# Cross-attention of a two-layer encoder step: cached keys transposed before the units, the sample as a seventeenth unit, the output product by k-tile, and feature transposes in four PSUM banks

## The chip, the core and the metric

The kernel runs on one core of a Trainium2 chip. The metric is device time in microseconds (us), the median of repeated runs.
## What is computed

Two transformer-like layers run for two request groups: 512 prompt tokens and 32 sample tokens, handled side by side as 544 columns. Each layer has three mixing branches (FoX attention, latent attention called MLA, and a gated recurrence called HGRN), then cross-attention into 256 memory tokens, then an MLP. The part at hand, cut from the reference:

```python
def attend(q, k, v, bias, mask, scale):
    s = jnp.einsum('bthd,bshd->bhts', q, k).astype(jnp.float32) * scale
    p = jax.nn.softmax(s, axis=-1).astype(v.dtype)
    return jnp.einsum('bhts,bshd->bthd', p, v)

# in trunk_layer, after the three mixing branches
h = rmsnorm(x, g_norm[2])
qx = (h @ w_xq).reshape(B, T, X_HEADS, X_DIM)          # 4 heads of 128
ox = attend(qx, mem_k, mem_v, None, None, X_DIM ** -0.5).reshape(B, T, X_HEADS * X_DIM)
x = x + rmsnorm(ox @ w_xo, g_norm[3])

# prompt group: keys and values come from this step's memory tokens
mk = (mem_prompt @ w_mem_k[l]).reshape(Bp, N_MEM, X_HEADS, X_DIM)
# sample group: they come from a cache
x, st = layer(x, pos_s, past, cache_mem_k[l], cache_mem_v[l], l)
```

## The kernel before

Every wide product (`gemm`) is done in three passes for precision: the weights and the activations are split into a high and a low part, and high by high, high by low and low by high are added up in PSUM (lines 800 to 802). POOL splits each block of weights (lines 734 and 736) after SyncE has loaded it. Activations lie feature-major, 128 features on the partitions and 544 tokens in the columns.

The order of the work on each engine is written out by hand. Eight PSUM banks are shared: two pairs, G0 and G1, for products and for transposed probabilities, and four single banks A0, A1, T and O. `plan_layer` lists every use of every bank in order. PE may fill a bank again only when the reader of its last content has released it (`bank_free`), and `emptied` waits until a named content has been read.

Cross-attention (kind `"x"`) is a pipeline over 16 units, four blocks of 128 prompt tokens times four heads. At step i PE makes the scores of unit i (L1316, banks A0, A1, T in turn), transposes the probabilities of unit i-2 (L903, "PT"), and multiplies those of unit i-3 with the values (L942, bank O, one fill of it for the four heads of a block). DVE takes each row's maximum (L1954, L1957), ACT the exponential (L1373) and the copy of the transposed probabilities (L1487). DVE divides a block's output by the row sums into `xo_tok` (L1941, L1942, `outputs`).

The 32 sample tokens attend to cached keys, which arrive token-major and are transposed on PE (tile `xsK`, L903) into `xsKT`. Before the change that happens at steps 4 and 8 of the pipeline, in the G banks (`PREPARED`). The sample's scores (L1329, four heads in four groups of 32 partitions) come after the last unit, followed by maximum, exponential and scaling into `xsP` (L1971 to L1981, L1373), the transposes of `xsP` (L957), and the product with cached values (L1336). In the MLA and FoX sections a sample is handled in the same style.

`to_features` then transposes a branch's token-major outputs back (16 transposes, L903 on `xo_tok`, `fo_tok` or `mo_tok`): four transposes fill a bank, ACT rounds the bank to the high part `r_hi` (L1539), and DVE subtracts to get the low part `r_lo` (L1990) and releases the bank. Before the change the four features use O, T, O, T. In FoX and MLA one product for a gate (`gate_product`, operand `h_hi`) stands behind the transposes and before the first product that reads `r_hi`. In cross-attention there is none: the output product `xo` (L800 with operand `r_hi`) follows, and it waits for the last feature before it starts.

Of the kernel before, what the change touches and what calls it, by code (L numbers as in the profile page):

```python
# [28 lines left out]
P = 128  # L29
# [139 lines left out]
def split_buffers():  # L169
# [22 lines left out]
    "x": {4: ("xs", "KT", 0), 8: ("xs", "KT", 1)},  # L192
# [4 lines left out]
END_BANKS = ("T", "O", "A0", "A1")  # L197

# [6 lines left out]
def plan_layer(t, count, layer):  # L205
# [26 lines left out]
    def attention(kind, heads):  # L232
        n = TB * heads
        gate((kind, -1))
        for i in range(n + 3):
# [4 lines left out]
            if i >= 3 and (i - 3) % heads == 0:  # L240
                t.add("O", (kind, "O", (i - 3) // heads), heads)
            if i in PREPARED[kind]:
                gemm(PREPARED[kind][i])
# [96 lines left out]
    gemm(*[("xq", n) for n in range(4)])  # L340
    attention("x", X_HEADS)
    sample("xs", ("A0",), 1)
# [28 lines left out]
def hybrid_encoder(nc, A, O):  # L371

    with ExitStack() as ctx:
# [272 lines left out]

        def keys(kind, qb):
# [135 lines left out]
        def gemm(pe, name, hi, lo, cols=(0, NT), wait_h=None, wait_r=None):  # L783
# [138 lines left out]
        def attention(pe, kind, scores, values, dv, prepare):  # L922
# [370 lines left out]
        def pe_layer(pe):  # L1293
# [17 lines left out]
            xq = S["xq"]  # L1311
            emptied(pe, ("memv", "tok", 1)), emptied(pe, ("memv", "tok", 0))
# [5 lines left out]
            def cached_memory(name):  # L1318
                j = name[2]
                if j == 0:  # L1320
                    pe.wait_ge(DMA["xsc"], since(DMA["xsc"], 32))
                transposes(pe, name, [(S["xsK"][:, b, P * (2 * j + f):P * (2 * j + f) + P], 256 * f + P * b)
                                      for f in range(2) for b in range(MB)])
# [1289 lines left out]
```

## Time and profile before

| | |
|---|---|
| runs shown | 2681.39, 2684.69, 2682.97 us; median 2682.97 us |
| profiled execution | 2684.98 us, its span 2683.0 us |
| mean granted TensorE clock | 0.974 |
| PE / DVE / ACT / POOL busy | 2551.6 / 1078.9 / 724.4 / 1212.7 us |
| chain that ended last, shares | PE 83%, DVE 9%, ACT 4%, issue 3%, DMA 1%, POOL 1% |

Busy times are of matmuls whose ends are modelled, so that a busy PE need not be a PE at its peak. A group of instructions carries the idle time of its engine just before it and what ended that idle time. A timeline row gives a start, a duration, and in brackets the idle time before it with its releaser; neighbouring instructions of one kind are merged into one row with a count.

### The profile page before, as it was taken

To read this page: it belongs to the slowest core of one execution; us is meant where nothing else is said; L and a number is where in the kernel's file an instruction comes from. 1 tells how busy PE (TensorE), PEld (TensorE's weight loads), DVE (VectorE), ACT (ScalarE), POOL (GpSimd) and SP (SyncE) were. 2 spreads that over 40 slices of the span, in tenths; PEclk is the share of its full clock that TensorE was granted. 3 is DMA by queue.
4 is the path that set the end of the run, shared out by engine and by line. 5 is a ranking of instruction groups with operands and counts; after the bars stand their busy time and mean duration, and the time that the engine had idled before them with its cause. 6 is when DMAs were issued, how large, how long until landed. Compare 5 with 4: busy or idle time off the path is not lost.

```text
span 2683.0 us, 43622 instructions
## 1 busy us (share of the span) xinstructions
PE 2551.6 (95%) x18694; PEld 2382.5 (89%) x18694; DVE 1078.9 (40%) x1747; ACT 724.4 (27%) x1696; POOL 1212.7 (45%) x700
## 2 busy tenths in 40 slices
PE   8999999998899899999999999999988998999998
PEld 7878976997799799999998789679978988999998
DVE  6442223377644341221383321324786344311224
ACT  2053123134423430010122522331253135210112
POOL 4412521564465255565553034216554741655653
PEclk9999999999999999999999999899999999999999
DMA  5403410230143123333234133103302430332232
GB/s 174 132 21 92 115 50 9 80 91 24 50 154 93 45 77 89 88 87 87 79 112 128 36 90 90 43 17 88 81 25 87 130 101 17 95 87 87 87 87 73
DMA packets 354537, 214.61 MB, mean 80 GB/s; under 512 B 22317, under 2 KB 347241, under 8 KB 353705
## 3 DMA queue, kind: packets, MB, share of 16 engines
q1 hardware_dynamic: 320488, 179.73, 23.5%
q10 hardware_dynamic: 33856, 32.10, 3.8%
q8 instruction: 148, 2.42, 0.4%
q14 instruction: 45, 0.36, 0.0%
HBM read 196.09 MB, written 15.71 MB: 79 GB/s over the span
## 4 chain that ended last, share of the span: by engine, by line
PE 83%; DVE 9%; ACT 4%; issue 3%; DMA 1%; POOL 1%; SPq 0%; ACTq 0%; DVEq 0%; POOLq 0%
PE psum L802 20%; PE psum L800 20%; PE psum L801 19%; PE psum L903 2%; PE psum L942 2%; PE psum L812 1%; PE psum L1227 1%; PE psum L1115 1%; PE psum L1038 1%; PE psum L846 1%; DVE square_sum_and_rs L2210 1%; PE psum L848 1%; PE psum L847 1%; PE psum L829 1%; PE psum L831 1%
## 5 line engine op out<-in xcount | busy, mean ns | idle before, releaser
L734 POOL CAST w_hi<-w_raw 128x1024 fp32r<-128x1024 f32 x313 | 338.3, 1081 | 1312.3 <-PE psum L802 1124.3
L736 POOL TENSOR_TENSOR w_lo<-w_raw,w_hi 128x1024 fp32r<-128x1024 f32 x313 | 793.1, 2534 | 25.1
L800 PE MATMUL psum<-h_hi,w_hi 128*128 128x272 f32 x2656 | 772.8, 291 | 6.5 <-POOL w_lo L736 3.5
L802 PE MATMUL psum<-h_hi,w_lo 128*128 128x272 f32 x2656 | 771.0, 290 | 0.0
L801 PE MATMUL psum<-h_lo,w_hi 128*128 128x272 f32 x2656 | 766.2, 288 | 0.0
L800 PEld LDWEIGHTS psum<-h_hi,w_hi 128*128 128x128 f32 x2656 | 502.6, 189 | 10.6 <-issue 5.6
L801 PEld LDWEIGHTS psum<-h_lo,w_hi 128*128 128x128 f32 x2656 | 503.0, 189 | 0.7 <-issue 0.5
L802 PEld LDWEIGHTS psum<-h_hi,w_lo 128*128 128x128 f32 x2656 | 501.6, 189 | 0.0
L800 PE MATMUL psum<-r_hi,w_hi 128*128 128x272 f32 x1584 | 459.8, 290 | 9.0 <-DVE hE L2304 3.3
L802 PE MATMUL psum<-r_hi,w_lo 128*128 128x272 f32 x1584 | 461.3, 291 | 0.0
L801 PE MATMUL psum<-r_lo,w_hi 128*128 128x272 f32 x1584 | 457.5, 289 | 0.0
L800 PEld LDWEIGHTS psum<-r_hi,w_hi 128*128 128x128 f32 x1584 | 300.2, 190 | 11.4 <-DVE r_lo L1990 3.6
L801 PEld LDWEIGHTS psum<-r_lo,w_hi 128*128 128x128 f32 x1584 | 301.0, 190 | 0.0
L802 PEld LDWEIGHTS psum<-r_hi,w_lo 128*128 128x128 f32 x1584 | 300.6, 190 | 0.0
L1834 ACT ACTIVATE t<-t 128x544 f32<-128x544 f32 x64 | 42.2, 659 | 580.1 <-DVE t L2361 580.1
L2361 DVE SCALAR_TENSOR_TENSOR t<-psum,square_sum_and_rs 128x544 f32<-128x544 f32 (+1 forms) x66 | 46.5, 707 | 283.4 <-PE psum L802 269.5
L2003 DVE TENSOR_SCALAR x<-psum 128x544 f32<-128x544 f32 (+1 forms) x56 | 35.1, 637 | 278.3 <-PE psum L802 278.3
L2377 DVE TENSOR_TENSOR U<-U,psum 128x544 f32<-128x544 f32 x44 | 31.7, 721 | 205.5 <-PE psum L802 177.5
L747 POOL TENSOR_TENSOR hE<-hf 128x544 f32<-128x544 f32 (+1 forms) x52 | 57.4, 1104 | 100.6 <-DVE square_sum_and_rs L2210 100.6
L1227 PE MATMUL psum<-gate_exp,square_sum_and_rs 128*128 128x128 f32 x448 | 68.5, 300 | 29.8 <-DVE square_sum_and_rs L2210 29.8
L1373 ACT ACTIVATE gate_exp<-psum,negmax 128x256 f32<-128x256 f32 (+3 forms) x128 | 66.0, 516 | 99.5 <-DVE negmax L1954 50.9
L1227 PEld LDWEIGHTS psum<-gate_exp,square_sum_and_rs 128*128 128x128 f32 x448 | 59.0, 205 | 36.3 <-issue 31.5
(407 smaller groups left out, 3964.2 us busy)
## 6 DMA issues: line engine op xcount, KB each, us to landing
w_raw<-in_w_in SPq DMA_DIRECT2D x116, 512.0 KB, 3.8
w_raw<-in_w_up SPq DMA_DIRECT2D x64, 512.0 KB, 4.0
w_raw<-in_w_down SPq DMA_DIRECT2D x64, 512.0 KB, 4.0
w_raw<-in_w_branch SPq DMA_DIRECT2D x24, 512.0 KB, 3.4
w_raw<-in_w_out SPq DMA_DIRECT2D x16, 512.0 KB, 4.1
x_kept<-x SPq DMA_DIRECT2D x2, 2176.0 KB, 10.6
x<-x_kept SPq DMA_DIRECT2D x2, 2176.0 KB, 9.0
fKc<-in_cache_fox_k ACTq DMA_DIRECT2D x4, 1024.0 KB, 8.1
```

The source lines that it names most:

```text
L734: nc.gpsimd.tensor_copy(high, raw[:, at % RAW, :]).then_inc(high_split, 1)
L736: nc.gpsimd.tensor_tensor(low, raw[:, at % RAW, :], high.bitcast(F32), ALU.subtract).then_inc(weights_split, 1)
L747: eng.tensor_tensor(e, w, w[:, :, half - 1:half].to_broadcast(list(e.shape)), ALU.subtract) \
L800: pe.matmul(dst, whi[:, k, :], hi[:, k, c0:c1], start=k == 0, stop=False)
L801: pe.matmul(dst, whi[:, k, :], lo[:, k, c0:c1], start=False, stop=False)
L802: last = pe.matmul(dst, wlo[:, k, :], hi[:, k, c0:c1], start=False, stop=k == kt - 1)
L903: last = pe.transpose(bank[0:cols, at:at + rows], tile, ident[0:rows, 0:rows])
L942: last = pe.matmul(dst[:, h * dv:(h + 1) * dv], PT[:, u % 2, b * P:(b + 1) * P], values(b, h), start=b == 0, stop=b == nb - 1)
L1227: last = pe.matmul(G[:, 0, P * tb:P * tb + P], k[:, P * tb:P * tb + P], q[:, P * tb:P * tb + P], start=True, stop=True)
L1373: return nc.scalar.activation(out, in_, ACT.Exp, **kw)
L1834: nc.scalar.activation(S["t2"][:, m % 2, :], S["t1"][:, m % 2, :], ACT.Square)
L2361: V.scalar_tensor_tensor(like(t1[:, c], src), src, 0.0, like(rs[:, c], src), ALU.max, ALU.mult).then_inc(empty_sem(part), 1)
```

## The change

1. The cached keys are transposed before the first unit, into the banks O and T, and ACT copies them before its first unit. The G banks and steps 4 and 8 are free of them.
2. The sample's scores are made at step 16 of the pipeline, in bank A1, as if they were a seventeenth unit; DVE takes their maximum and does the whole sample before the last block's `outputs`, and ACT takes their exponential between its copies for units 14 and 15.
3. The first `xo` product goes by k-tile and waits for feature k only when it comes to it.
4. `to_features` uses the banks T, O, A0, A1 for its four features, in FoX, MLA and cross-attention alike.

```diff
-    "x": {4: ("xs", "KT", 0), 8: ("xs", "KT", 1)},
+    "x": {},
...
+X_SAMPLE_BANK = SCORE_BANKS[TB * X_HEADS % 3]
...
+            if kind == "x" and i == n:
+                t.add(X_SAMPLE_BANK, ("xs", "S", "one"))
...
     def to_features(kind):
         for f in range(4):
-            tr((kind, "feat", f))
+            t.add(END_BANKS[f], (kind, "feat", f))
         gate((kind, "feat"))
...
     gemm(*[("xq", n) for n in range(4)])
+    t.add("O", ("xs", "KT", 0)), t.add("T", ("xs", "KT", 1))
     attention("x", X_HEADS)
-    sample("xs", ("A0",), 1)
+    tr(("xs", "PT", 0))
+    t.add("A0", ("xs", "PV"))
     to_features("x")
...
-            if wait_h is not None or wait_r is not None:
+            if wait_h is not None or wait_r is not None or wait_of is not None:
                 order = [(k, a) for k in range(kt) for a in range(len(parts))]
             for k, a in order:
                 c0, c1 = parts[a]
                 if a == 0 and wait_h is not None:
                     pe.wait_ge(h_lo_ready, since(h_lo_ready, wait_h + k + 1))
+                if a == 0 and wait_of is not None:
+                    wait_of(k)
...
+                if i == len(units) and sample_scores is not None:
+                    sample_scores()
...
+            pe.wait_ge(DMA["xsc"], since(DMA["xsc"], 32))
+            for j in range(2):
+                transposes(pe, ("xs", "KT", j), [(S["xsK"][:, b, P * (2 * j + f):P * (2 * j + f) + P], 256 * f + P * b)
+                                                 for f in range(2) for b in range(MB)])
             emptied(pe, ("memv", "tok", 1)), emptied(pe, ("memv", "tok", 0))
             emptied(pe, ("xq", 3)), emptied(pe, (("xq", 2), 1)), emptied(pe, ("xq", 1)), emptied(pe, ("xq", 0))
 
...
-            attention(pe, "x", scores, lambda b, h: S["mv_tok"][:, b, P * h:P * h + P], X_DIM, cached_memory)
-            emptied(pe, ("xs", "KT", 0)), emptied(pe, ("xs", "KT", 1))
-            dst = bank_free(pe, ("xs", "S", "A0"))
-            for j in range(4):
-                last = pe.matmul(dst[32 * j:32 * j + 32, 0:N_MEM], xq[:, j, SEQ:NT], S["xsKT"][:, j, :],
-                                 start=True, stop=True)
-            last.then_inc(fill_sem(("xs", "S", "A0")), 1)
+            def sample_scores():
+                emptied(pe, ("xs", "KT", 0)), emptied(pe, ("xs", "KT", 1))
+                dst = bank_free(pe, ("xs", "S", "one"))
+                for j in range(4):
+                    last = pe.matmul(dst[32 * j:32 * j + 32, 0:N_MEM], xq[:, j, SEQ:NT], S["xsKT"][:, j, :],
+                                     start=True, stop=True)
+                last.then_inc(fill_sem(("xs", "S", "one")), 1)
+
+            attention(pe, "x", scores, lambda b, h: S["mv_tok"][:, b, P * h:P * h + P], X_DIM, None, sample_scores)
             sample_transposes(pe, "xs", N_MEM)
...
             to_features(pe, "x")
-            emptied(pe, ("x", "feat", 3))
             for n in range(TAIL[5]):
-                gemm(pe, ("xo", n), r_hi, r_lo)
+                gemm(pe, ("xo", n), r_hi, r_lo, wait_of=(lambda k: emptied(pe, ("x", "feat", k))) if n == 0 else None)
             tail(pe, 5, r_hi, r_lo)
...
+                    if kind == "x" and i == len(units):
+                        sample_exp(act, "xs", N_MEM)
                     if i - 1 in PREPARED[kind]:
                         keep_prepared(act, PREPARED[kind][i - 1])
...
+            def sample(act, kind, n_keys, o_out, prepared=()):
+                PTs = SBUF_P[kind][1]
+                if kind != "xs":
+                    sample_exp(act, kind, n_keys)
                 for name in prepared:
                     keep_prepared(act, name)
...
+                keep_prepared(act, ("xs", "KT", 0)), keep_prepared(act, ("xs", "KT", 1))
                 attention(act, "x")
                 sample(act, "xs", N_MEM, S["xoS"][:, :, :])
...
                     if h == 2 and qb:
                         outputs(qb - 1)
+                if kind == "x":
+                    sample(v, "xs", N_MEM, False)
                 outputs(TB - 1)
```

PE at the start of cross-attention, before: behind the last product of `xq` (L802) stand the scores of units 0 to 2 (`mkT` is the prompt's keys), then the first transposed probabilities (`gate_exp`).

```order
L802 MATMUL psum<-h_hi,w_lo 128x272
L1316 MATMUL psum<-mkT,xq 128x256 [waits emptied_G1,emptied_O,emptied_G0,emptied_A0,emptied_T]
L1316 MATMUL psum<-mkT,xq 128x256 [waits emptied_A1]
L1316 MATMUL psum<-mkT,xq 128x256 [waits emptied_T]
L903 MATMUL psum<-constants,gate_exp 128x128 [waits emptied_G1,emptied_A0]
L903 MATMUL psum<-constants,gate_exp 128x128
L1316 MATMUL psum<-mkT,xq 128x256 [waits emptied_A0]
```

The same place after the change:

```order
L815 MATMUL psum<-h_hi,w_lo 128x272
L916 MATMUL psum<-constants,xsK 128x128 [waits emptied_O,dma_xsc]
L916 MATMUL psum<-constants,xsK 128x128 x3
L916 MATMUL psum<-constants,xsK 128x128 [waits emptied_T]
L916 MATMUL psum<-constants,xsK 128x128 x3
L1335 MATMUL psum<-mkT,xq 128x256 [waits emptied_G1,emptied_O,emptied_G0,emptied_A0,emptied_T]
L1335 MATMUL psum<-mkT,xq 128x256 [waits emptied_A1]
L1335 MATMUL psum<-mkT,xq 128x256 [waits emptied_T]
L916 MATMUL psum<-constants,gate_exp 128x128 [waits emptied_G1,emptied_A0]
```

The eight transposes of the cached keys (`xsK`) now stand between the last `xq` product and the wait for its scaled result (the wait with `emptied_G1` and others); the third score waits for T, which the second group of these transposes fills.

PE at the end of cross-attention, before: the last units' transposes and products, then the sample's scores (`xsKT`), its transposed probabilities (`xsP`) and its product (`xsV`).

```order
L942 MATMUL psum<-mv_tok,square_sum_and_rs 128x128 [waits emptied_G0]
L942 MATMUL psum<-mv_tok,square_sum_and_rs 128x128
L903 MATMUL psum<-constants,gate_exp 128x128 [waits emptied_G0,emptied_A0]
L903 MATMUL psum<-constants,gate_exp 128x128
L942 MATMUL psum<-mv_tok,square_sum_and_rs 128x128 [waits emptied_G1]
L942 MATMUL psum<-mv_tok,square_sum_and_rs 128x128
L942 MATMUL psum<-mv_tok,square_sum_and_rs 128x128 [waits emptied_G0]
L942 MATMUL psum<-mv_tok,square_sum_and_rs 128x128
L1329 MATMUL psum<-xsKT,xq 32x256 [waits emptied_A0,emptied_G1,emptied_G0]
L1329 MATMUL psum<-xsKT,xq 32x256 x3
L957 MATMUL psum<-constants,xsP 128x128 [waits emptied_T,sample_probs]
```

The same place after:

```order
L1341 MATMUL psum<-xsKT,xq 32x256 [waits emptied_A1,emptied_T,emptied_O]
L1341 MATMUL psum<-xsKT,xq 32x256 x3
L916 MATMUL psum<-constants,gate_exp 128x128 [waits emptied_G1,emptied_T]
L916 MATMUL psum<-constants,gate_exp 128x128
L957 MATMUL psum<-mv_tok,square_sum_and_rs 128x128 [waits emptied_G0]
L957 MATMUL psum<-mv_tok,square_sum_and_rs 128x128
L916 MATMUL psum<-constants,gate_exp 128x128 [waits emptied_G0,emptied_A0]
L916 MATMUL psum<-constants,gate_exp 128x128
L957 MATMUL psum<-mv_tok,square_sum_and_rs 128x128 [waits emptied_G1]
L957 MATMUL psum<-mv_tok,square_sum_and_rs 128x128
L957 MATMUL psum<-mv_tok,square_sum_and_rs 128x128 [waits emptied_G0]
L957 MATMUL psum<-mv_tok,square_sum_and_rs 128x128
```

The sample's scores moved ahead of the last two units' transposes and the last three units' products; the wait for `sample_probs` stands where it stood, behind the last unit.

DVE at the same place, before (`negmax` is a maximum, `xo_tok` a block's output, `xsP` the sample's probabilities):

```order
L1954 TENSOR_REDUCE negmax<-psum 128x1 [waits filled_A0]
L1957 TENSOR_SCALAR negmax<-negmax 128x1 [waits vector_chain]
L1941 RECIPROCAL row_inv<-row_sum 128x4 [waits filled_O]
L1942 TENSOR_TENSOR xo_tok<-psum,row_inv 128x512 [waits vector_chain]
L1971 TENSOR_REDUCE negmax<-psum 128x1 [waits filled_A0]
L1974 TENSOR_SCALAR negmax<-negmax 128x1 [waits vector_chain]
L1978 TENSOR_REDUCE row_inv<-row_sum 128x1 [waits emptied_A0]
L1979 RECIPROCAL row_inv<-row_inv 128x1 [waits vector_chain]
L1981 TENSOR_SCALAR xsP<-xsP,row_inv 128x256 [waits vector_chain]
```

and after:

```order
L1976 TENSOR_REDUCE negmax<-psum 128x1 [waits filled_A0]
L1979 TENSOR_SCALAR negmax<-negmax 128x1 [waits vector_chain]
L1995 TENSOR_REDUCE negmax<-psum 128x1 [waits filled_A1]
L1998 TENSOR_SCALAR negmax<-negmax 128x1 [waits vector_chain]
L2002 TENSOR_REDUCE row_inv<-row_sum 128x1 [waits emptied_A1]
L2003 RECIPROCAL row_inv<-row_inv 128x1 [waits vector_chain]
L2005 TENSOR_SCALAR xsP<-xsP,row_inv 128x256 [waits vector_chain]
L1963 RECIPROCAL row_inv<-row_sum 128x4 [waits filled_O]
L1964 TENSOR_TENSOR xo_tok<-psum,row_inv 128x512 [waits vector_chain]
```

The last block's `xo_tok` moved behind the sample; the sample's sum waits for ACT's exponential (`emptied_A1`), and `xo_tok` is queued behind that wait.

## Rows read from the trace of the kernel before

**Rows 1.** The page: busy time by engine, and a group with the idle time before it.
```profile
PE 2551.6 (95%) x18694; PEld 2382.5 (89%) x18694; DVE 1078.9 (40%) x1747; ACT 724.4 (27%) x1696; POOL 1212.7 (45%) x700
...
L734 POOL CAST w_hi<-w_raw 128x1024 fp32r<-128x1024 f32 x313 | 338.3, 1081 | 1312.3 <-PE psum L802 1124.3
```

**Rows 2.** Waits of PE, both layers: line, releaser, us in total, times, longest.
```profile
PE psum L903 <- DVE r_lo L1990: 7.8, 6, 1.9
...
PE psum L957 <- DVE xsP L1981: 4.6, 2, 2.3
...
PE psum L903 <- ACT xsKT L1475: 3.1, 4, 0.8
```

**Rows 3.** PE in time order, cross-attention of layer 0: start, duration, what.
```profile
877.33 1.53 PE L1316 MATMUL psum<-mkT,xq 128*128 128x256 f32 x6 [0.97 <-issue]
...
880.75 0.60 PE L1316 MATMUL psum<-mkT,xq 128*128 128x256 f32 x2
...
881.85 0.60 PE L903 MATMUL psum<-constants,xsK 128*128 128x128 f32 x4
882.29 0.60 PE L1316 MATMUL psum<-mkT,xq 128*128 128x256 f32 x2
...
887.22 0.60 PE L1316 MATMUL psum<-mkT,xq 128*128 128x256 f32 x2
...
893.68 0.60 PE L1316 MATMUL psum<-mkT,xq 128*128 128x256 f32 x2
...
898.75 0.38 PE L903 MATMUL psum<-constants,gate_exp 128*128 128x128 f32 x2
...
900.90 0.64 PE L1329 MATMUL psum<-xsKT,xq 128*32 128x256 f32 x8
903.86 0.44 PE L957 MATMUL psum<-constants,xsP 128*128 128x128 f32 x2 [2.32 <-DVE xsP L1981]
904.75 2.04 PE L1336 MATMUL psum<-xsPT,xsV 128*128 128x32 f32 x16 [0.46 <-ACT xsPT L1518]
906.61 1.95 PE L903 MATMUL psum<-constants,xo_tok 128*128 128x128 f32 x8
909.17 1.97 PE L903 MATMUL psum<-constants,xo_tok 128*128 128x128 f32 x8 [0.62 <-DVE r_lo L1990]
912.54 0.59 PE L800 MATMUL psum<-r_hi,w_hi 128*128 128x272 f32 x1 [1.40 <-DVE r_lo L1990]
```

**Rows 4.** DVE in time order, the sample's maximum and two feature steps.
```profile
901.83 0.41 DVE L1971 TENSOR_REDUCE negmax<-psum 128x1 f32<-128x256 f32 x1
...
908.43 1.48 DVE L1990 TENSOR_TENSOR r_lo<-psum,r_hi 128x512 fp32r<-128x512 f32 x2 [0.67 <-ACT r_hi L1539]
```

**Rows 5.** Stretches: length, busy (instructions) by engine, granted clock, DMA.
```profile
254.50:260.00 5.50, 4.27 (x35) 3.86 (x34) 3.86 (x6) 2.24 (x4) 3.40 (x2) 1.00 0.10 17
...
471.00:473.00 2.00, 2.00 (x11) 2.00 (x9) 1.38 (x2) 1.70 (x4) 0.00 (x0) 0.50 0.35 118
...
877.00:900.00 23.00, 19.39 (x131) 16.36 (x132) 11.51 (x39) 15.23 (x50) 3.24 (x2) 1.00 0.15 47
...
912.50:916.50 4.00, 3.96 (x17) 3.96 (x18) 0.00 (x0) 0.00 (x0) 0.00 (x0) 0.50 0.00 0
917.00:921.00 4.00, 4.00 (x34) 4.00 (x33) 0.00 (x0) 1.38 (x3) 0.15 (x1) 1.00 0.02 4
```

**Rows 6.** PE, feature transposes of FoX in layer 0 and the product behind them.
```profile
254.51 1.03 PE L903 MATMUL psum<-constants,fo_tok 128*128 128x128 f32 x8
...
257.78 0.37 PE L800 MATMUL psum<-h_hi,w_hi 128*128 128x272 f32 x1
```

**Rows 7.** The same in MLA of layer 0.
```profile
466.65 1.07 PE L903 MATMUL psum<-constants,mo_tok 128*128 128x128 f32 x8
...
471.26 0.57 PE L800 MATMUL psum<-h_hi,w_hi 128*128 128x272 f32 x1
```

**Rows 8.** Issue of the load of cached keys: count, issue ns, first and last start.
```profile
L681 ACTq DMA_DIRECT2D xsK<-in_cache_mem_k x2: 488/488/489, 740.8 to 2065.5; - x2
```

More of the change, by code:

```diff
@@ L645, in hybrid_encoder, with sample_parts, sample_scores_of @@
                   "mlas": (S["msP"], S["msPT"]), "xs": (S["xsP"], S["xsPT"])}
+        def sample_parts(kind):
+            return [(kind, "S", b) for b in (("one",) if kind == "xs" else ("A0", "A1", "T"))]
+        def sample_scores_of(kind):
+            return BANK[X_SAMPLE_BANK] if kind == "xs" else SCORES
         def keys(kind, qb):
@@ L920, in tokens, with attention @@
                 last.then_inc(fill_sem((kind, "tok", tb)), 1)
-        def attention(pe, kind, scores, values, dv, prepare):
+        def attention(pe, kind, scores, values, dv, prepare, sample_scores=None):
             units = prompt_units(HEADS[kind])
@@ L1499, in attention, with sample_exp @@
                             sigmoids(act, *GATES[at])
-            def sample(act, kind, n_keys, o_out, prepared=()):
-                Ps, PTs = SBUF_P[kind]
+            def sample_exp(act, kind, n_keys):
+                Ps = SBUF_P[kind][0]
                 act.wait_ge(row_max, since(row_max, RMAX[kind] + 1))
+                scores = sample_scores_of(kind)
                 for j, c0 in enumerate(range(0, n_keys, 512)):
                     c1 = min(c0 + 512, n_keys)
-                    name = (kind, "S", ("A0", "A1", "T")[j])
-                    exp(Ps[:, c0:c1], SCORES[:, c0:c1], bias=negmax[:, 63:64], scale=SCALE[kind],
+                    name = sample_parts(kind)[j]
+                    exp(Ps[:, c0:c1], scores[:, c0:c1], bias=negmax[:, 63:64], scale=SCALE[kind],
                         accum_out=rsum[:, 60 + j:61 + j]).then_inc(empty_sem(name), 1)
+            def sample(act, kind, n_keys, o_out, prepared=()):
+                PTs = SBUF_P[kind][1]
+                if kind != "xs":
+                    sample_exp(act, kind, n_keys)
                 for name in prepared:
@@ L1961, in attention @@
                         outputs(qb - 1)
+                if kind == "x":
+                    sample(v, "xs", N_MEM, False)
                 outputs(TB - 1)
             def sample(v, kind, n_keys, masked):
-                banks = ("A0", "A1", "T")[:-(-n_keys // 512)]
-                for b in banks:
-                    filled(v, (kind, "S", b))
+                parts, scores = sample_parts(kind), sample_scores_of(kind)
+                for part in parts:
+                    filled(v, part)
                 if masked:
@@ L1970, in sample @@
                     step(v, V.tensor_tensor(new, new, cst[:, K_SAMPLE:K_SAMPLE + DEC_SEQ], ALU.add))
-                ins = V.tensor_reduce(negmax[:, 63:64], SCORES[:, 0:n_keys], AX.X, ALU.max, negate=True)
+                ins = V.tensor_reduce(negmax[:, 63:64], scores[:, 0:n_keys], AX.X, ALU.max, negate=True)
                 if SCALE[kind] != 1.0:
@@ L1975, in sample @@
                 ins.then_inc(row_max, 1)
-                for b in banks:
-                    emptied(v, (kind, "S", b))
-                step(v, V.tensor_reduce(rinv[:, 62:63], rsum[:, 60:60 + len(banks)], AX.X, ALU.add))
+                for part in parts:
+                    emptied(v, part)
+                step(v, V.tensor_reduce(rinv[:, 62:63], rsum[:, 60:60 + len(parts)], AX.X, ALU.add))
                 step(v, V.reciprocal(rinv[:, 63:64], rinv[:, 62:63]))
@@ L2337, in dve_cross @@
                 attention(v, "x", None, X_DIM)
-                sample(v, "xs", N_MEM, False)
                 o_low(v, "x")
```

8 lines of the change are left out of this document (1 added, 7 removed).

## The prediction

> **What bounds the kernel now.** I read the page first: PE is busy for 95% of the span, and POOL, the next engine that could set the pace, spends 1312.3 us idle before its weight splits, most of it waiting for PE to finish a product [rows 1]. So PE's own sequence sets the end, and a change is worth what it takes out of PE's waits, out of its instructions, or out of the time at the lower clock. Next I read PE's waits. Three lines of them lie where the edits are: transposes that wait for DVE's `r_lo` (7.8 us in 6 waits: FoX, MLA and cross-attention of both layers), the sample's transposes that wait for `xsP` (4.6 us in 2), and transposes that wait for ACT's copy of `xsKT` (3.1 us in 4) [rows 2]. Last I read the timeline of these places in layer 0 and the granted clock there. A wait in the list is only PE's idle time; what an edit saves I take from start to start, since the pipeline drains and refills around a wait. Layer 1 runs the same instructions, and the counts of the waits are pairs, so I double layer 0.
>
> **The feature banks in FoX and MLA.** A group of four transposes takes 0.44 us from its start to the next instruction (882.29 - 881.85) [rows 3], so sixteen take 1.76 us at the higher clock. In FoX the sixteen and their wait take 257.78 - 254.51 = 3.27 us [rows 6]; with four banks nothing is waited for, since A0 and A1 were last read before the gate product that precedes the transposes: 1.5 us gained. In MLA they take 471.26 - 466.65 = 4.61 us [rows 7]: 2.85 us gained. There A1 holds the sample's output when the transposes begin; feature 3 needs it only 1.3 us (three groups) later, by when ACT has copied it. What follows in both is a product that reads `h_hi`, so features 2 and 3 that are ready late delay nothing; its own length, some 6 us (48 matmuls at 4/32 us, the rate at 1.00 [rows 5]), is the cover for ACT's and DVE's eight steps.
>
> MLA also loses clock: 471 to 473 us ran at a granted clock of 0.50 [rows 5], behind a wait for a bank. In 4 us at 0.50 PE began 17 matmuls, in 4 us at 1.00 34 [rows 5]; each count holds one that began earlier, so I take 45% of such time as lost. With the wait gone I expect the clock to stay up: 0.45 x 1.75 us = 0.8 us. FoX lost none, as its stretch is at 1.00 [rows 5]. Together 1.5 + 2.85 + 0.8 = 5.15 us a layer. Bounds: at least the two start-to-start gains without clock, 4.35; at most those and the wait that FoX of layer 1 has over that of layer 0, some 0.3 more.
>
> **Cached keys ahead of the units.** Eight transposes, 0.88 us, leave steps 4 and 8. Four units from 880.75 to 887.22 took 6.47 us, from 887.22 to 893.68 6.46 us, and the four without key transposes, from 893.68 to 898.75, 5.07 us [rows 3]. So 1.40 + 1.39 = 2.79 us go. The 0.88 us reappear ahead of unit 0, where PE now idles 0.97 us for DVE's scaling of `xq` [rows 3]: hidden; if that cover were gone they would cost 0.88. The keys were asked for at 740.8 us [rows 8], over 130 us before. The third score then waits for ACT's two copies out of O and T. ACT has nothing else to do there; I charge 0, at most 0.5.
>
> **The sample as seventeenth unit, and the end of the section.** I carry the times of layer 0 on. The place of 898.75 comes at 895.96. There the sample's scores go in: 0.64 us as a row that includes the drain of the last one [rows 3], so I take 0.5. From 898.75 to the sample's scores, which follow the last unit, took 2.15 us [rows 3]; the last unit thus ends at 898.6. I add 0.3, because ACT's exponential for the sample now stands before its copy for unit 15, and the last product waits for that copy: 898.9. On DVE the maximum can start at 896.5, and from its start to PE's transposes of `xsP` took 903.86 - 901.83 = 2.03 us [rows 3, 4]; with 0.2 for a busy ACT that is 898.7, just before PE gets there. So the wait of 2.32 us [rows 3] is gone. What DVE now does late is the last block's output, queued behind the sample's steps. It needed some 0.9 us between PE's last unit, which ended before 900.90, and the sample's maximum at 901.83 [rows 3, 4], and now ends at about 900.0. Nobody needs it before the feature transposes, for PE still has the transposes of `xsP` with ACT's copy (904.75 - 903.86 = 0.89) and the sample's product (906.61 - 904.75 = 1.86) [rows 3]: features start at 901.65.
>
> Feature 0 was released 2.56 us after the features' start (909.17 - 906.61) [rows 3], with PE at the lower clock; at the higher one I take 2.35, so that the first `xo` product starts at 904.0 instead of 912.54: 8.5 us gained, the 2.79 included. Its k-tiles then need a feature every 0.75 us (six matmuls), and DVE delivers one every 0.74 us (1.48 for two) [rows 4]. If the product waited for all four features as before, it would start 3 x 0.74 = 2.2 us later: that is what the third edit is worth.
>
> From 912.5 to 916.5 the `xo` product ran at 0.50 [rows 5]. Before it PE had only the short sample product and waits. Most of these waits go, so I count the clock as kept: 0.45 x 4 = 1.8 us. That is the least certain term. If it goes the other way, the sixteen transposes run at half rate as well (1.95 us for eight [rows 3]).
>
> **The sum.** 5.15 + 8.5 + 1.8 = 15.45 us a layer, 30.9 us in two. Against the profiled execution's 2684.98 us that is 2654.1. That execution is 2.0 us above the median of the runs, 2682.97, so I forecast 2652 us. SyncE's and POOL's queues are not touched: weights are split as PE frees buffers, and POOL's idle time says it follows.
>
> On the clock the Trainium skill has a rule that speaks against the last term. Under "TensorE: Matmul & The Clock Gate", Part 4 (PE-mode transpose), it says that the high clock "doesn't engage for transpose-mode (it doesn't count as PE-busy the same way)". By it, the feature transposes would not hold the clock up however closely they follow each other. The trace does not bear it out in FoX: 254.5 to 260 us, whose first 3.3 us hold nothing but transposes and a wait, stayed at 1.00 [rows 5, 6]. By the rule the sum would be that of the first rival.
>
> **Rivals.** First, the clock still falls at the end of cross-attention and in MLA. For it: the sample's product, 16 matmuls of 32 columns, and PE's rest of half a microsecond before `xo` remain, and this is the place where it fell before. Against it: 877 to 900 us with PE busy 19.39 of 23 us stayed at 1.00 [rows 5], and the long waits are gone. Price: the features end at 901.65 + 3.5 = 905.15, so `xo` starts 1.2 us later; 1.8 and 0.8 are not gained: 3.8 a layer, 2660 us.
>
> Second, the seventeenth unit does not hide: ACT's and DVE's in-order queues put the sample's steps behind those of units 14 and 15, and PE still waits for `xsP` as long as now. For it: DVE has only 0.2 us to spare in my sum. Against it: its steps need 2.03 us, and PE's remaining units fill 2.15. Price: the 4.6 us of [rows 2]: 2657 us.
>
> Third, on the other side: the lower clock takes hold at the start of the units, where PE waits for `xq`, and stays until `xo`. At 1.00 a unit's instructions fill PE (5.07 us for four units, 0.4 of it the wait at a block's end), so 16 units at half rate take up to 17 us longer; with the first rival's 3.8 that is 42 us in two layers against 30.9: 2694 us. It decides once some 11 of 16 units run at 0.50. For it: nothing here but that the clock does fall elsewhere. Against it: that stretch is at 1.00 with more waiting than it will have [rows 5].
>
> Fourth, less lower clock than I count, as later stretches at 0.50 move or vanish with the shift of all that follows; one such stretch, as that in MLA, is worth about 0.8 to 1.8 us, and three or four of them give 2647 us.
>
> **How the numbers follow.** Forecast 2652: 0.55; first rival 2660: 0.25; second 2657: 0.08; fourth 2647: 0.07; slower, 2694: 0.03; 0.02 for no change (something absorbs all). The range takes the third rival out and the others in: from 2647 less 3, by the bounds of the FoX and cover terms and the runs' spread, to 2660 plus 5.5 for the keys' transposes and the third score left uncovered (1.4 a layer) and the sample's wait in part: 2644 to 2665.5. A change of 0.2%, 5.4 us, is about what a measurement of this kernel can tell from none; so faster 0.95, same 0.02, slower 0.03.
>
> **What would show it.** Right: no wait of transposes for `r_lo` left, or under 1 us in all; none for `xsKT`; the wait for `xsP` below 0.5 us each; four units always in 5.1 us; from the first score to `xo` 26 to 27 us instead of 35.2 (912.54 - 877.33 [rows 3]); the first `xo` product at 1.00. Wrong: a wait of PE's first feature transpose for `xo_tok`, a wait for T at the third score, or k-tiles of the first `xo` product spaced by more than 0.75 us at a granted clock of 1.00.

## The result: 39 us faster, 8 us more than forecast

The changed kernel takes 2643.19 us (median of 4 runs, 2638.22 to 2646.06) against 2682.18 of the kernel before (4 runs, 2679.5 to 2684.69): a ratio of 0.9849, interval 0.9831 to 0.9866. The forecast was 2652, its range began at 2644. The profiled executions lie further apart than the medians: 2640.68 against 2684.98, spans of 2638.9 and 2683.0 us.

The page and the clock of the changed kernel; the rows that answer to [rows 1], and the span with the mean granted clock:

```profile
PE 2532.3 (96%) x18694; PEld 2369.8 (90%) x18694; DVE 1079.0 (41%) x1747; ACT 723.7 (27%) x1696; POOL 1212.9 (46%) x700
...
L745 POOL CAST w_hi<-w_raw 128x1024 fp32r<-128x1024 f32 x313 | 338.9, 1083 | 1270.2 <-PE psum L815 1080.3
```

Span and mean granted clock of the changed kernel, and of the kernel before:

```profile
core 0: 2638.9 us, clock 0.982
```
```profile
core 0: 2683.0 us, clock 0.974
```

PE runs the same 18694 instructions. A mean clock of 0.974 means 2 x 0.026 x 2683 = 140 us at the lower level, 0.982 some 95 us: part of the gain is clock. POOL's idle time fell by 42.1 us, nearly all of the span's 44.1: it follows PE, as it did before.

Cross-attention of layer 0 in the changed kernel, PE in time order (start, duration, what, idle before it), which answers to [rows 3]:

```profile
867.00 1.04 PE L916 MATMUL psum<-constants,xsK 128*128 128x128 f32 x8
868.13 1.53 PE L1335 MATMUL psum<-mkT,xq 128*128 128x256 f32 x6
...
871.56 0.60 PE L1335 MATMUL psum<-mkT,xq 128*128 128x256 f32 x2
...
876.63 0.60 PE L1335 MATMUL psum<-mkT,xq 128*128 128x256 f32 x2
...
881.69 0.60 PE L1335 MATMUL psum<-mkT,xq 128*128 128x256 f32 x2
...
886.85 0.64 PE L1341 MATMUL psum<-xsKT,xq 128*32 128x256 f32 x8
...
889.64 0.40 PE L972 MATMUL psum<-constants,xsP 128*128 128x128 f32 x2
890.50 1.97 PE L1350 MATMUL psum<-xsPT,xsV 128*128 128x32 f32 x16 [0.46 <-ACT xsPT L1539]
892.31 1.94 PE L916 MATMUL psum<-constants,xo_tok 128*128 128x128 f32 x16
894.53 0.36 PE L813 MATMUL psum<-r_hi,w_hi 128*128 128x272 f32 x1 [0.28 <-DVE r_lo L2014]
```

The keys' eight transposes stand ahead of the first score. Four units take 5.07 and 5.06 us (871.56 to 876.63 to 881.69); the transposes of `xsP` begin without a wait; sixteen feature transposes are one row without a break; `xo` starts 26.40 us after the first score (35.21 before), in layer 1 26.41.

The same place as stretches (length, busy and instructions of PE, PEld, DVE, ACT, POOL, granted clock, DMA), which answers to [rows 5]:

```profile
888.00:892.00 4.00, 3.48 (x29) 3.02 (x28) 1.69 (x6) 1.41 (x5) 0.00 (x0) 1.00 0.01 2
892.00:896.00 4.00, 3.72 (x33) 3.52 (x33) 2.60 (x5) 2.51 (x6) 0.00 (x0) 1.00 0.00 0
896.00:900.00 4.00, 4.00 (x34) 4.00 (x33) 0.18 (x1) 1.13 (x2) 0.00 (x0) 1.00 0.00 0
```

The clock stays at 1.00 through the features and the `xo` product, 34 instructions in 4 us where there were 17.

FoX's and MLA's features of layer 0, which answer to [rows 6, 7]:

```profile
252.67 1.91 PE L916 MATMUL psum<-constants,fo_tok 128*128 128x128 f32 x16
254.33 0.37 PE L813 MATMUL psum<-h_hi,w_hi 128*128 128x272 f32 x1
...
463.22 1.95 PE L916 MATMUL psum<-constants,mo_tok 128*128 128x128 f32 x16
464.92 0.37 PE L813 MATMUL psum<-h_hi,w_hi 128*128 128x272 f32 x1
```

1.66 us in FoX (3.27 before), 1.70 in MLA (4.61 before). None of the three waits of [rows 2] is in the changed kernel's list. At their places it has these two, both layers together: for ACT's copy of the sample's transposed probabilities, as before (0.46 us a layer [rows 3]), and of the first `xo` product for a feature:

```profile
PE psum L1350 <- ACT xsPT L1539: 0.9, 2, 0.5
...
PE psum L813 <- DVE r_lo L2014: 0.6, 2, 0.3
```

So each step did what the forecast said. To size the steps, I cut both profiles at the same instructions. "Touched" is FoX's features, MLA's with the first 46 instructions of the product behind them, and cross-attention from its first score to 110 instructions into `xo`:

| both layers, us | forecast | before | after | gain in this pair |
|---|---|---|---|---|
| FoX features | 3.0 | 6.84 | 3.33 | 3.5 |
| MLA features and clock behind | 7.3 | 22.64 | 15.16 | 7.5 |
| cross-attention and `xo`'s clock | 20.6 | 102.00 | 80.62 | 21.4 |
| touched | 30.9 | 131.5 | 99.1 | 32.4 |
| all other code | 0 | 2551.5 | 2539.8 | 11.7 |

The surprise is the last line: 11.7 us in code that no edit touches, and in the medians some 6.6 (39.0 - 32.4).

### The profile page after: what moved, and what is told of

Read it like the earlier page. It is cut to its first block, busy times and chain, and to the rows that moved or that the text cites. A ratio compares the mean times of both kernels' runs of the same rounds, so it can differ in the third digit from the quotient of the medians.

```text
span 2638.9 us, 43622 instructions
## 1 busy us (share of the span) xinstructions
PE 2532.3 (96%) x18694; PEld 2369.8 (90%) x18694; DVE 1079.0 (41%) x1747; ACT 723.7 (27%) x1696; POOL 1212.9 (46%) x700
## 4 chain that ended last, share of the span: by engine, by line
PE 84%; DVE 8%; ACT 3%; issue 2%; DMA 1%; POOL 1%; SPq 0%; ACTq 0%; DVEq 0%; POOLq 0%
PE psum L815 20%; PE psum L813 20%; PE psum L814 20%; PE psum L916 2%; PE psum L957 2%; PE psum L825 1%; PE psum L1242 1%; PE psum L1130 1%; DVE square_sum_and_rs L2234 1%; PE psum L859 1%; PE psum L1053 1%; PE psum L861 1%; PE psum L860 1%; PE psum L842 1%; PE psum L844 1%
```

## The experiments

Theory A: the time outside lies in stretches at the lower clock that differ from one execution to the next, and the one profile I summed from was not a mean. Rival B: the shift of all later work removed them for good. "Other code" below is all that is not touched. Each kernel ran beside the kernel before on the same chip; ratios are to that.

**The two kernels again, unaltered.**

> The changed kernel once more, unaltered. The first pair of profiles differs by 44.1 us of span: 32.5 us of it in code that the edits touch (FoX features 1.61 + 1.91, MLA features 2.91 + 2.65 and the clock behind them 0.77 + 1.15, cross-attention from first score to first xo 8.81 + 8.83, the clock behind that about 3.9) and 11.6 us in code that no edit touches, all of it where the two profiles differ in stretches at the lower clock. Theory A (these stretches differ from one execution to the next, whatever the kernel): the touched segments repeat within 0.1 us each, but several of the stretches of untouched code lie elsewhere than in the first profile of this kernel, and the total at the lower clock is between 80 and 130 us (98 in the first). Rival B (the shift of all later work removed them for good): the stretches are the same ones as in the first profile, total 98 within 4 us. Time 2638 to 2647 by both.

2642.87 us, ratio 0.9853 (0.9836 to 0.987). Touched code took 99.08 us (99.10 in the first), to the hundredth in nearly every part. All other code took 2542.10 instead of 2539.8; a stretch at 0.50 from 230.9 to 237.7 us is new, others are 3.4 us longer or shorter, and the rest lie in the same places. The total at 0.50 is 101.3 us against 97.8, which both theories allow: this run leans to Theory A by one stretch and does not decide.

> The kernel before once more, unaltered. Theory A: the stretch of 13.7 us at the lower clock in MLA's attention of layer 1 (1722 to 1736 us) is gone or elsewhere, as is that at 220 to 227 us in one of the two; the total is some 110 to 140 us (138 in the first profile), and MLA 469 to 473, cross-attention 906 to 917 and 2234 to 2245 are there again, as they hang on long waits. Rival B: the same stretches as in the first profile within 4 us. Time 2679 to 2685 by both.

2678.82 us; the ratio of this copy to its own twin is 0.9987 (0.9978 to 0.9996), so about 0.15% is what such a comparison can miss. All other code took 2540.8 us instead of 2551.5. The stretch of 13.7 us in MLA of layer 1 is gone, others are new, and the total at 0.50 is 131.9 us against 139.9: Theory A. But touched code took longer, 135.3 instead of 131.5, as the lower clock in cross-attention began earlier. PE there, and a stretch of it:

```profile
900.73 0.69 PE L957 MATMUL psum<-constants,xsP 128*128 128x128 f32 x2 [2.32 <-DVE xsP L1981]
901.88 3.62 PE L1336 MATMUL psum<-xsPT,xsV 128*128 128x32 f32 x16 [0.46 <-ACT xsPT L1518]
905.32 1.95 PE L903 MATMUL psum<-constants,xo_tok 128*128 128x128 f32 x8
```
```profile
901.00:905.00 4.00, 3.54 (x17) 3.14 (x16) 0.00 (x0) 0.37 (x1) 0.00 (x0) 0.50 0.00 0
```

The same program, the same wait of 2.32 us, but the sample's product takes 3.62 us instead of 2.04 [rows 3]: here the clock fell right behind the wait, in the first profile only with the features, from 906.5 us. The stretch at 0.50 around `xo` lasted 13.7 and 17.1 us in the two layers instead of 10.2 each.

> The kernel before a third time, for the spread of its own profile. Touched code between 131.5 and 135.3 us as in the first two, all else between 2540 and 2552; the stretch of 13.7 us at the lower clock in MLA's attention of layer 1 (in one of the first two) there or not.

2682.57 us. Cross-attention 104.7 us (102.0 and 106.0 in the first two), touched code 134.3, other code 2546.3; in MLA of layer 1 a stretch of 3.4 us instead of 13.7. Three profiles of one program thus give 131.5, 135.3 and 134.3 us in touched code, and 10.7 us of spread outside it.

The place of that 13.7 us shows what changes between executions. PE's wait and the stretch behind it in layer 1, first of the kernel before, then of the changed kernel:

```profile
1722.03 0.30 PE L903 MATMUL psum<-constants,gate_exp 128*128 128x128 f32 x1 [1.32 <-ACT ckvT L1475]
```
```profile
1722.50:1735.50 13.00, 13.00 (x37) 7.96 (x36) 3.50 (x11) 6.09 (x17) 0.00 (x0) 0.50 0.09 29
```
```profile
1700.05 0.30 PE L916 MATMUL psum<-constants,gate_exp 128*128 128x128 f32 x1 [1.32 <-ACT ckvT L1488]
```
```profile
1700.50:1713.50 13.00, 12.33 (x62) 7.21 (x60) 5.53 (x17) 8.14 (x24) 0.00 (x0) 1.00 0.09 30
```

One wait of 1.32 us in code that is the same in both, behind it 37 instructions in 13 us at 0.50, or 62 at 1.00. It is worth 5.66 us (MLA's attention 214.51 against 208.84), and two profiles of nine without FoX's edit have it.

**Parts of the change.** Features in four banks alone; FoX's and MLA's alone; and the units alone (keys ahead and the seventeenth unit, with features in two banks and the wait for all four):

```diff
 def to_features(kind):            # feat_only: all three kinds
-            tr((kind, "feat", f))
+            t.add(END_BANKS[f], (kind, "feat", f))   # mla_only, fox_only, fox_mla: if kind is so named
```

> The kernel before with the feature transposes of FoX, MLA and cross-attention in four banks, nothing else. FoX 3.5 us and MLA 5.6 + 1.9 us, as in the changed kernel; in cross-attention the last wait of the features goes, about 1 us a layer, with the lower clock still there, since the wait for the sample's probabilities stays. Theory A: 13 us in code that the edit touches, the rest chance: 2667 to 2673 against 2682. Rival B (the shift of what follows is worth as much again): 2664 or less.

2660.96 us, 0.9926 (0.9908 to 0.9944): 21 us, more than Theory A's 13. Touched code took 118.3 us, 13.2 us less than in the first profile but 17.0 less than in the second; other code 2539.9. Against the mean of the three profiles above (133.7 and 2546.2) that is 15.4 and 6.3 us. Rival B's number, then; of the surplus over 13, some 2 us lie in the clock of cross-attention and 6 outside.

> The changed kernel with all feature transposes in two banks again and the first xo product waiting for all four features: of the change only the cached keys ahead and the sample as a seventeenth unit are left. First score to first feature 24.2 us as in the changed kernel, then features with one bank wait and the wait for feature 3, about 4.7 us instead of 2.2: 6.3 us a layer saved against the kernel before. Theory A with the clock kept behind it: 2 x 6.3 + 3.9 = 16.5, so 2666 us. If the clock falls again behind the bank wait of 1.5 us: 2670.

2665.68 us, 0.9942 (0.9926 to 0.9958): the time of a clock that is kept, but it was not kept. Touched code 119.2, other code 2547.7. The two-bank wait is back, and the clock falls behind it, in `xo`:

```profile
904.03 1.26 PE L916 MATMUL psum<-constants,xo_tok 128*128 128x128 f32 x8 [1.06 <-DVE r_lo L2015]
906.69 0.41 PE L813 MATMUL psum<-r_hi,w_hi 128*128 128x272 f32 x1 [1.40 <-DVE r_lo L2015]
```
```profile
907.00:910.00 3.00, 3.00 (x15) 3.00 (x14) 0.00 (x0) 0.00 (x0) 0.00 (x0) 0.50 0.00 0
```

> The kernel before with the four banks in MLA's features alone. Touched code: 2 x 2.8 us in the features and 2 x 0.9 us of clock behind them = 7.4 us. Five profiles of kernels with this edit show 402.5 to 404.1 us from MLA's product to the first score of layer 1, four without it 406.3 to 408.6, of which the touched product explains 1.1. Theory D (an echo: without the lower clock behind MLA, HGRN's and the memory's stretches of layer 1 lose 3 us more): 402.5 to 404.1 here, and with it some 12 us in all, 2669 to 2671 against 2681. Rival (chance, or the other edits): 405 to 407.5 here, 2673 to 2675.

2674.54 us, 0.997 (0.9958 to 0.9982): 6.9 us against 7.5 in its touched code. Layer 1 gave the 403.4 us that Theory D wants, but layer 0 rose (406.54, against 404.3 to 406.1 in the kernel before), and the unaltered kernel's third profile has 404.0 without the edit. The 12 us in all that Theory D wants are not there.

> The kernel before with the four banks in FoX's features alone. Touched: 1.6 + 1.9 = 3.5 us. In code that no edit touches five profiles of kernels with the four banks in FoX, MLA and cross-attention took 2539.8 to 2545.2 us, eight of kernels without them in FoX 2540.8 to 2551.5: 5.6 us apart in the mean, mostly in MLA's attention (208.86 us in all layers with FoX's edit, 210.4 or 214.5 in six of sixteen without) and in HGRN and the memory product (3.1 us more in some). Theory E (FoX's edit ends these): MLA's attention 208.9 in both layers, and 3.5 + 2 to 6 us in all, 2672 to 2676 against 2681. Rival (chance): some 2678, and 210.4 or 214.5 may show.

2674.47 us, 0.9977 (0.9965 to 0.9989): 7.0 us, twice its touched 3.5; the interval reaches from 2.9 to 9.4 us. MLA's attention took 208.85 and 208.83 us and other code 2542.5, as Theory E has it.

> The kernel before with the four banks in FoX's and MLA's features. Touched: 3.5 + 7.4 = 10.9 us. Theory E: 13 to 17 us in all, 2664 to 2668 against 2681, untouched code 2539 to 2545. Rival (chance): 2670, untouched code at 2546 or above.

2666.76 us, 0.9944 (0.9931 to 0.9958): 14.7 us, interval 11.3 to 18.5, against 11.0 in the touched code; other code 2542.9, as Theory E has it. Against `mla_only` FoX's edit is worth 7.8 us by the medians, 7.0 by the ratios.

> The changed kernel with FoX's features in two banks again. Theory E: 3.5 us of its own and 2 to 6 us that come back in MLA's attention, HGRN and the memory product: 2649 to 2653 against 2643. Rival (chance): 2646.5, and untouched code at 2540 to 2544 in its profile.

```diff
-            t.add(END_BANKS[f], (kind, "feat", f))
+            t.add(END_BANKS[f], (kind, "feat", f)) if kind != "fox" else tr((kind, "feat", f))
```

2648.82 us, 0.9879 (0.9865 to 0.9893): some 6 to 7 us over the changed kernel (5.95 by the medians, 7.0 by the ratios), again nearly twice 3.5. All three comparisons point to Theory E. Of the profiles, MLA's attention exceeds 208.9 us in 6 of 18 layers without FoX's edit and in none of 16 with it; but in this kernel's own profile it does not, and its other code took 2542.6 us, the rival's number. So FoX's second half is likely and not shown: the intervals reach its touched 3.5 us.

**Undoing single steps of cross-attention in the changed kernel.**

> The changed kernel with the first xo product waiting for all four features, as before; the four banks, the keys ahead and the seventeenth unit stay. The product starts three of DVE's steps later, 3 x 0.62 to 0.74 us = 1.9 to 2.2 us a layer; so from the first feature transpose to xo 4.1 to 4.4 us instead of 2.22. Theory A (the lower clock in cross-attention follows a rest of PE): behind this rest of some 2 us the xo product has a stretch at 0.50 of 3.4 us in both layers, 1.5 us more each: 2 x (2.0 + 1.5) = 7 us, 2650 against 2643. Theory C (it follows only the rest for the sample's probabilities ahead of it, which is gone): 4 us, 2647.

```diff
-gemm(pe, ("xo", n), r_hi, r_lo, wait_of=(lambda k: emptied(pe, ("x", "feat", k))) if n == 0 else None)
+emptied(pe, ("x", "feat", 3))      # once, ahead of the loop
+gemm(pe, ("xo", n), r_hi, r_lo)
```

2650.11 us, 0.9879 (0.9867 to 0.9892): 7.2 us over the changed kernel's 2642.87. Layer 0, PE, and the stretch behind:

```profile
893.82 1.95 PE L916 MATMUL psum<-constants,xo_tok 128*128 128x128 f32 x16
897.74 0.39 PE L813 MATMUL psum<-r_hi,w_hi 128*128 128x272 f32 x1 [1.98 <-DVE r_lo L2015]
```
```profile
899.30:902.30 3.00, 3.00 (x15) 3.00 (x15) 0.00 (x0) 0.00 (x0) 0.00 (x0) 0.50 0.00 0
```

The wait costs 1.71 us from start to start (3.93 against 2.22) and 1.53 by the clock behind it (15.44 against 13.91 for 110 instructions), in both layers: 6.5 of the 7.2. A wait of 2 us costs nearly its length once more. Theory A of this run, to the size.

> The changed kernel with the sample's scores, maximum and exponential behind the sixteen units again; four banks, keys ahead and k-tiles stay. The rest for the sample's probabilities returns: first score to first feature 24.2 + 2.3 = 26.5 us. Theory A: with it the lower clock returns, 7 to 14 us of it a layer, around the rest and in the features and the xo product behind it: 2 x (2.3 + 3 to 5) = 11 to 15 us, 2654 to 2658 against 2643. Theory C' (the lower clock hung on the bank waits of the features, which stay away): 2 x 2.3, 2648.

```diff
-if i == len(units) and sample_scores is not None: sample_scores()     # in the loop of units
+sample_scores()                                                      # behind attention(...)
```

with the plan's, ACT's and DVE's steps moved alike. 2650.49 us, 0.9882 (0.9868 to 0.9896): 7.6 us, between the two theories. Layer 0:

```profile
895.64 0.44 PE L971 MATMUL psum<-constants,xsP 128*128 128x128 f32 x2 [2.32 <-DVE xsP L2000]
896.54 2.60 PE L1350 MATMUL psum<-xsPT,xsV 128*128 128x32 f32 x16 [0.46 <-ACT xsPT L1536]
898.95 3.65 PE L915 MATMUL psum<-constants,xo_tok 128*128 128x128 f32 x16
```

The wait is back to the hundredth, and the sixteen transposes run at half rate (3.65 instead of 1.94). The lower clock lasts 6.8 and 3.4 us, not 7 to 14: with four banks and k-tiles no further wait follows. The wait explains 4.6 of the 7.6, the clock most of the rest. In its profile, the longest of the four runs, the section is 8.4 us longer.

**Keeping PE at work while it waits.**

> The kernel before, with PE kept at work while it rests for the sample's probabilities: into the bank that the transposes of the probabilities overwrite next, 18 transposes of the identity in layer 0, 13 plain products of 128 columns in layer 1, about 2 us each; nobody reads them. No wait is shorter, no work is less. Theory A (the rest costs more than its own length, by the clock behind it): the features of cross-attention run at 1.00 in both layers, 4.8 us to xo instead of 5.93, and the units before them hold no lower clock; 1.1 to 5 us a layer, 2672 to 2679 against 2680. If transposes do not hold the clock, only layer 1 shows this. Rival (the clock falls for another reason, with or without work): first feature to xo 5.93 in both layers, no gain.

```diff
 def sample_transposes(pe, kind, n_keys):
+    if kind == "xs":
+        fill = one_bank(bank_free(pe, (kind, "PT", 0)))
+        for _ in range(18): pe.transpose(fill[:, 0:P], ident, ident)
+        # or: pe.matmul(fill[:, 0:P], mv_tok[:, 0, 0:P], mv_tok[:, 0, 0:P])
     pe.wait_ge(sample_probs, ...)
```

2676.67 us, 0.9975 (0.9965 to 0.9986). Layer 0 (transposes) fell to 0.50 in the features, layer 1 (products) stayed at 1.00: 5.75 and 4.79 us to `xo`. The time, 6.4 us under the kernel before, lies in Theory A's range, but only one of the two layers shows its mechanism; the next two runs repeat it.

> The kernel before with PE kept at work in its rest for the sample's probabilities by 9 plain products of 128 columns in both layers (18 passes of PE, about 2.2 us; nobody reads them). In the kernel with products in layer 1 alone that layer's features and xo product stayed at 1.00. Theory A (a rest costs more than its length, by the clock behind it, and products in the rest prevent it): features of cross-attention to xo 4.8 us in both layers instead of 5.93, the 110 instructions behind 13.9 to 15.4 instead of 15.8, and no lower clock in the units: 2.5 to 5 us a layer, 2671 to 2676 against 2681. Rival (that layer 1 was one lucky execution): 5.9 and 15.8 in one layer at least, 2677 to 2681.

2677.43 us, 0.9986 (0.9975 to 0.9996). Layer 0 stayed up, layer 1 fell with the same products in the same place:

```profile
905.00:909.00 4.00, 2.91 (x25) 2.67 (x25) 1.07 (x3) 1.54 (x4) 0.00 (x0) 1.00 0.00 0
...
2229.00:2233.00 4.00, 2.46 (x11) 1.58 (x9) 2.35 (x4) 2.01 (x4) 0.00 (x0) 0.50 0.00 0
```

> The same with 18 transposes of the identity in both layers, about 2 us. In layer 0 of the kernel with transposes there the clock fell behind them all the same. If transposes in the rest do not keep the clock up as products do: features 5.7 to 5.9 us in both layers, no gain, 2678 to 2682, and a median 4 us or more above that of the kernel with products. If they do: 4.8 us, and no difference between the two.

2678.12 us, 0.9989 (0.9976 to 1.0001), both layers fell. So transposes kept the clock up in none of three layers, products in two of three; but the two times differ by 0.7 us, and the unaltered copy has the ratio 0.9987. These two show no gain, and the 0.9975 of the first was not repeated. The other waits for the features' banks (0.62 and 1.40 us) were still there.

> The changed kernel with PE kept at work in five rests of a layer that no edit touches and behind which both profiles of the changed kernel show a lower clock: transposes of the identity into a bank that is overwritten next: 13 ahead of FoX's first output product, 11 and 13 ahead of two levels of HGRN's first head, 18 ahead of a level of its last head, 15 ahead of the first memory product. Theory A: the stretches at 0.50 behind these rests go, in part or all: 20 to 45 us less of them in all, 9 to 20 us less time, 2623 to 2634 against 2643. Rival (these stretches do not hang on the rests): no gain, or 1 to 5 us slower, as the transposes outlast the rests.

```diff
+fill_wait(pe, G[:, 0, 0:P], {(0, 0): 11, (0, 3): 13, (3, 6): 18}.get((h, lv), 0))   # HGRN, ahead of its wait
+fill_wait(pe, bank_free(pe, memory_name(i))[:, 0, 0:P], 15)                         # first memory product
+if kind == "fox" and u == 0: fill_wait(pe, bank_free(pe, name)[:, 0:P], 13)         # first FoX output
```

The clock rose as Theory A wants, and the time did not fall: 2645.26 us, 0.9865 (0.9849 to 0.9882). The mean clock, and two of the places:

```profile
core 0: 2640.6 us, clock 0.988
```
```profile
136.09 0.30 PE L920 MATMUL psum<-constants,gate_exp 128*128 128x128 f32 x1
136.23 1.58 PE L902 MATMUL psum<-constants 128*128 128x128 f32 x13
137.65 0.33 PE L963 MATMUL psum<-fv_tok,square_sum_and_rs 128*128 128x64 f32 x2
...
755.57 1.86 PE L902 MATMUL psum<-constants 128*128 128x128 f32 x15 [1.81 <-DVE U L2053]
757.18 0.36 PE L813 MATMUL psum<-m_hi,w_hi 128*128 128x256 f32 x1
```

In FoX there was no wait at that place, so 1.4 us of transposes were simply added; at the memory product the wait moved ahead of them, and 1.6 us were added behind it. In HGRN the stretches went: from MLA's product to the first score 13.7 us less at 0.50 in each layer than in the second profile of the changed kernel. But these parts got only 0.22 and 0.85 us shorter, with the memory's 1.6 us added back 1.8 and 2.5, not 0.45 x 13.7 = 6.2. (Against the first profile, 10.3 and 17.1 us less, one part got 1.19 us longer and the other 1.60 shorter.) One cause shows in layer 0: a group of products and the step behind it that waits for DVE, first of the changed kernel (second profile), where 620.0 to 626.8 us ran at 0.50, then of `fill`, at 1.00:

```profile
622.82 0.60 PE L859 MATMUL psum<-h_hi,w_hi 128*128 128x272 f32 x1
...
627.70 1.05 PE L1242 MATMUL psum<-gate_exp,square_sum_and_rs 128*128 128x128 f32 x8
```
```profile
619.08 0.39 PE L859 MATMUL psum<-h_hi,w_hi 128*128 128x272 f32 x1
...
623.40 1.13 PE L1250 MATMUL psum<-gate_exp,square_sum_and_rs 128*128 128x128 f32 x8 [1.03 <-DVE square_sum_and_rs L2242]
```

The products took 3.29 us instead of 4.88, and then PE waited 1.03 us for DVE where it had not waited: two thirds of the gain went there.

This run also shows that the clock can fall in the changed cross-attention, which `fill` leaves as it is. In its layer 1 the features and the start of `xo` ran at 0.50, with no wait in the 4 us before but the 0.46 us ahead of the sample's product:

```profile
2196.78 3.49 PE L920 MATMUL psum<-constants,xo_tok 128*128 128x128 f32 x16
```
```profile
2197.00:2200.00 3.00, 3.00 (x17) 3.00 (x15) 1.67 (x3) 2.27 (x5) 0.00 (x0) 0.50 0.00 0
```

The section took 41.4 us there, and 40.3 in the seven other layers with this code (both profiles of the changed kernel, `no_fox`, layer 0 of `fill`).

## Why the forecast was too small

**Right.** FoX and MLA by the start-to-start gains and the clock behind MLA (10.3 forecast, 11.0 in the pair of profiles). The keys: 5.07 and 5.06 us for four units, and the 0.88 us ahead of unit 0 hidden (1.26 us from the last `xq` product to the first score in both first profiles, both layers). The seventeenth unit: `xsP` without a wait, `xo` 26.4 us after the first score (26 to 27 forecast). The k-tiles: 1.7 us a layer by themselves (2.2 forecast), and 1.5 more by the clock, which the forecast did not ascribe to them. No wait of transposes for `r_lo`, none for `xsKT`. The second rival (the unit does not hide) is out by the rows above, and so is the first (the clock falls again) as the rule: it shows in one of eight layers, at 1.1 us. Against the profile it was made from, the sum of 30.9 was 32.4.

**Wrong: the size of cross-attention's terms, and nothing for all other code.** The first comes from reading one execution as the program. The time that the sum was taken from was not the error: the forecast goes from the median of 2682.97, and the kernel before came out at 2682.18.

First, the lower clock in cross-attention. The terms were "0.45 x 4 = 1.8 us" a layer, and 8.5 us up to the first `xo` product with the features' own half rate in it, read from an execution in which the stretch at 0.50 lasted 10.2 us in each layer. In two more of the same program it lasted 13.7 and 17.1, and 10.2 and 17.1. The section took 102.0, 106.0 and 104.7 us in these three, 104.2 in the mean (so it did in `mla_only`, `fox_only` and `fox_mla`, which leave it as it was: 102.1, 103.3 and 107.3), and 80.6 in the changed kernel: 23.6 us gained instead of 20.6. Most of that was in the 8.5: in the six layers of the three profiles the first `xo` product came 9.8 us later than in the changed kernel, in the mean, and the 1.8 was 2.1. `no_ktile` shows the mechanism apart from chance: a wait added, and a stretch of 3.4 us at 0.50 behind it in both layers.

Second, all other code was taken as equal. It took 2551.5, 2540.8 and 2546.3 us in the kernel before, so that 5.3 of the 11.7 us of the first pair are that one execution's distance from the mean of three; this does not move medians. With 23.6 + 7.5 + 3.5 = 34.6 us in the touched code, 4.4 of the 39.0 remain outside. This is the fourth rival, "later stretches at 0.50 move or vanish", to which I gave 0.07 with 2647 us; it came in part, on top of the longer stretches in cross-attention. Whether FoX's edit causes it (`fox_only`, `no_fox` and `fox_mla` against `mla_only` all show twice the touched gain) or the spread does stays open: the intervals of these runs hold both.

On the clock, the first feature transposes of cross-attention, sixteen in a row at 1.00 in both layers, and FoX's as before, speak against the rule of the Trainium skill in "TensorE: Matmul & The Clock Gate", Part 4 (PE-mode transpose), that the high clock does not engage for transposes. The three `hold` kernels lean its way (none of three layers against two of three) without a difference in time. The one layer of `fill` in which the clock fell in the features does not decide for it, as the same transposes held 1.00 in seven. The forecast's choice not to follow it was right for this change.

## What to carry to other kernels

A wait of PE of 2 us near other short work cost 1.7 us by itself and 1.5 us by the clock behind it; so when a chain of such waits can go as a whole, as here by a free bank for each group of four transposes and a product that waits k-tile by k-tile, count the waits and the clock, and expect the clock's share only with the last wait. From `units_only` to `no_ktile` the bank wait went, and cross-attention gained 0.86 us a layer while the 110 instructions of `xo` took 15.4 us in both; with the wait for four features gone too, they took 13.9. Before a sum of a per cent is made against one profile, ask how long its stretches at the lower clock are in a second one: three profiles of one program differed by 10.7 us in code that was the same. Where PE soon waits for DVE, part of what a higher clock gains is waited away.

## What was not expected of the hardware

The same instructions behind the same wait ran at 0.50 in one execution and at 1.00 in another (13 us behind a wait of 1.32 us, 5.66 us of time), and the lower clock in cross-attention began right behind a wait of 2.32 us in one execution and 2.6 us after the wait's end in another. Filling waits with work raised the mean clock from 0.982 and 0.981 to 0.988, and the time did not fall (2645.26 us against 2643.19 and 2642.87).
